# Fox keys in four half units of two k tiles, with the k tiles outside

**Trace summary.** One profiled execution on the slowest core, in us unless ns is written; L12 is line 12 of the kernel. 1 busy time (PEld: TensorE's weight loads), 2 busy tenths in 40 slices (PEclk: granted clock), 3 DMA queues, 4 the chain that ended last, 5 costly groups with the idle time before them and its releaser, 6 DMA issues.

```text
span 349.9 us, 4434 instructions; the slowest of 8 cores (337.6 to 349.9 us)
## 1 busy us (share of the span) xinstructions
PE 324.7 (93%) x1633; PEld 218.8 (63%) x1633; DVE 253.0 (72%) x349; ACT 208.6 (60%) x261; POOL 17.3 (5%) x22
## 2 busy tenths in 40 slices
PE   8799999997999998979979999978999999999991
PEld 8477875885678775746646766544545455455760
DVE  0584994957934695988958887999568876666883
ACT  2593607958532448665647765645359857385674
POOL 1005000000000000000150000000050000000000
PEclk9879999999699999999998999999899999999997
DMA  7999239942011599839994576914699999999201
GB/s 151 261 324 330 71 108 351 378 143 84 36 48 74 157 385 332 309 140 289 331 421 161 173 275 236 386 46 157 208 350 321 344 343 344 353 346 392 117 0 30
DMA packets 13024, 81.41 MB, mean 233 GB/s; under 512 B 1548, under 2 KB 1996, under 8 KB 4043
## 3 DMA queue, kind: packets, MB, share of 16 engines
q1 hardware_dynamic: 13003, 81.13, 67.5%
HBM read 80.86 MB, written 0.26 MB: 232 GB/s over the span
## 4 chain that ended last, share of the span: by engine, by line
PE 47%; DVE 26%; ACT 9%; issue 9%; DMA 6%; POOL 2%; SPq 1%; DVEq 0%; ACTq 0%; POOLq 0%
PE acc L736 7%; PE acc L737 6%; PE acc L738 6%; PE acc L909 6%; DVE w_lo L1343 5%; PE out L909 4%; DMA x_t<-xt 4%; DVE lo_h L1343 3%; ACT w_hi L1111 2%; DMA raw_x<-units 2%; PE out L1070 2%; DVE p_f L1503 2%; PE score L928 2%; PE turn L949 2%; PE score L925 2%
## 5 line engine op out<-in xcount | busy, mean ns | idle before, releaser
L1343 DVE TENSOR_TENSOR w_lo<-raw,w_hi 128x2048 fp32r<-128x2048 f32 (+1 forms) x31 | 67.6, 2184 | 20.5 <-ACT w_hi L1111 18.9
L1111 ACT ACTIVATE w_hi<-raw 128x2048 fp32r<-128x2048 f32 (+1 forms) x31 | 56.6, 1830 | 14.0 <-DMA raw<-units 8.0
L1239 ACT ACTIVATE p_f<-p_f,top 68x512 f32<-68x512 f32 x24 | 17.4, 724 | 27.5 <-DVE top L1506 27.2
L736 PE MATMUL acc<-w_hi,hw_hi 128*68 128x512 f32 x68 | 27.5, 404 | 0.0
L737 PE MATMUL acc<-w_hi,hw_lo 128*68 128x512 f32 x68 | 27.2, 400 | 0.0
L737 PE MATMUL acc<-h_hi,w_lo 128*128 128x512 f32 x62 | 25.7, 415 | 0.0
L1343 DVE TENSOR_TENSOR lo_more<-raw_more,w_hi 128x2048 fp32r<-128x2048 f32 x8 | 18.3, 2289 | 5.9 <-ACT w_hi L1111 5.4
L738 PE MATMUL acc<-w_lo,hw_hi 128*68 128x512 f32 x52 | 21.0, 403 | 0.0
L736 PE MATMUL acc<-h_hi,w_hi 128*128 128x512 f32 x46 | 19.2, 418 | 1.5 <-DVE h_lo L1431 1.5
L738 PE MATMUL acc<-h_lo,w_hi 128*128 128x512 f32 x46 | 18.7, 406 | 0.0
L928 PE MATMUL score<-w_hi,a_t 128*128 128x512 f32 x40 | 16.4, 409 | 0.0
(11 more groups left out here) (378 smaller groups left out, 794.9 us busy)
## 6 DMA issues: line engine op xcount, KB each, us to landing
raw<-units SPq DMA_DIRECT2D x39, 1024.0 KB, 12.2
raw_more<-units SPq DMA_DIRECT2D x15, 1024.0 KB, 11.7
raw_h<-units SPq DMA_DIRECT2D x8, 1024.0 KB, 12.0
raw_x<-units SPq DMA_DIRECT2D x6, 1024.0 KB, 6.6
raw_last<-units SPq DMA_DIRECT2D x2, 1024.0 KB, 10.9
x_t<-xt SPq DMA_DIRECT2D x3, 580.0 KB, 13.0
raw<-units SPq DMA_DIRECT2D x3, 512.0 KB, 10.6
w_sb<-w SPq DMA_DIRECT2D x2, 512.0 KB
```

The lines of the kernel that those rows point to most:

```text
L736: pe.matmul(to, hi, whi, start=first, stop=False)
L1111: return act.activation(dst, src, ACT.Copy, **kw)
L1239: act.activation(p, p, ACT.Exp, scale=slope(i), bias=top[:, i:i + 1], accum_out=sums[:, i:i + 1]).then_inc(exp_done, 1)
L1343: dve.tensor_tensor(lo_of(n)[:, part], raw_of(n)[:, part], hi_of(n)[:, part].bitcast(F), ALU.subtract).then_inc(w_lo_done, 1)
```

**Starting point.**

- time, median of 3 runs: 349.41 us (348.63 to 349.43)
- the profiled execution's own time: 351.69 us
- its span, slowest core (4): 349.9 us
- spans of the 8 cores: 337.6 to 349.9 us
- TensorE busy on that core: 324.7 us, 93%
- VectorE, ScalarE busy: 253.0 us (72%), 208.6 us (60%)
- read from memory: 80.86 MB, 232 GB/s over the span

**Reference program.**

```python
h = rmsnorm(x, norm_mix_g[l])
z = h @ w_in[l] + b_in[l]
(ga, gb, gc, fq, fk, fv, ff, cb, cc, cx,
 nq, nkc, nvc, nks, nvs, nkw, nvw, ng) = jnp.split(z, splits, axis=-1)
y_a = fox_attention(fq, fk, fv, ff) @ w_br_a[l]
y_b = (cb * causal_dwconv(cc * cx, sc_conv_w[l])) @ w_br_b[l]
y_c = nsa_attention(nq, nkc, nvc, nks, nvs, nkw, nvw, ng, ...) @ w_br_c[l]
mix = jax.nn.sigmoid(ga) * y_a + jax.nn.sigmoid(gb) * y_b + jax.nn.sigmoid(gc) * y_c
x = x + mix @ w_o[l]
u, v = jnp.split(rmsnorm(x, norm_ffn_g[l]) @ w_up[l], 2, axis=-1)
x = x + (jax.nn.silu(causal_dwconv(u, ffn_conv_w[l])) * v) @ w_down[l]
return rmsnorm(x, norm_final_g)
```

**Change tried.** The 512 fox columns come in four half units `("fk", i)` of two k tiles by 512 columns in place of kt0, kt1 and kt2. The order of loads is unit, two x tiles, unit, two x tiles, and so on; fv0 follows at once, ahead of the small tensors. TensorE holds four banks open (two `acc`, two `out`) and adds to all four key tiles with one k tile, then the next: high by high as soon as h_hi is there, then low by high, then high by low (`fox_keys`). The last unit goes bank by bank, with the sums of squares ahead of its fourth bank. VectorE adds the squares one tile at a time (step `add`) between the x tiles. The scaling of the four key tiles (step `scale`) and the window follow the root. There is one unit more than before, so raw slots 0 to 3 are those of fox units: fq1, fv1, kt3 and kt4 take them over, and `raw_x` is first used by kt5 (`X_SLOT_FROM`).

```diff
-KT_UNITS = ((0,), (1,), (2, 3), (4, 5), (6, 7), (8, 9))
+KT_UNITS = {3: (4, 5), 4: (6, 7), 5: (8, 9)}
+FK_UNITS = KT // 2
...
-    units = [("kt", 0), ("kt", 1), ("kt", 2), ("fv", 0), ("win", "fq", 0), ("win", "fq", 1), ("fv", 1), ("kt", 3), ("kt", 4), ("kt", 5)]
+    units = [("fk", i) for i in range(FK_UNITS)] + [("fv", 0), ("win", "fq", 0), ("win", "fq", 1), ("fv", 1), ("kt", 3), ("kt", 4), ("kt", 5)]
...
+X_SLOT_FROM = UNIT_NO["kt", 5]
...
-    steps = [("hi", 0), ("lo", 0), ("norm", 0, 2), ("sq", 0, 2), ("hi", 1), ("lo", 1), ("norm", 2, 4), ("sq", 2, 4), ("norm", 4, KT),
-             ("sq", 4, KT), ("squares", 0), ("hi", 2), ("lo", 2), ("squares", 1), ("hi", 3), ("root",), ("lo", 3)]
+    steps = [("hi", 0), ("lo", 0), ("norm", 0, 2), ("sq", 0, 2), ("hi", 1), ("lo", 1), ("norm", 2, 4), ("add", 1, 2), ("sq", 2, 4),
+             ("hi", 2), ("lo", 2), ("norm", 4, 6), ("add", 2, 4), ("sq", 4, 6), ("hi", 3), ("lo", 3), ("norm", 6, KT), ("add", 4, 6),
+             ("sq", 6, KT), ("add", 6, KT), ("sqrt_table",)]
...
+        if n == FK_UNITS - 1:
+            steps += [("root",), ("consts",)]
+        while n != FK_UNITS - 2 and highs + 1 < NU and (HI_BEFORE[highs + 1] if HI_BEFORE[highs + 1] is not None else n) <= n and highs + 1 <= n + ahead:
             highs += 1
             if not is_whole(highs):
                 steps.append(("hi", highs))
+            if n == FK_UNITS - 1 and highs == 5:
+                steps += [("scale",), ("window",), ("consts_low",)]
...
             load_unit(0)
             for i, (k, end) in enumerate(X_PARTS):
                 sp.dma_start(x_t[:, k:end, :], xt_d[:, k:end, :]).then_inc(x_loaded[i], 16)
-                if i == 1:
-                    load_unit(1)
-            load_unit(2)
+                if 0 < i < FK_UNITS:
+                    load_unit(i)
+            load_unit(FK_UNITS)
             for dst, src in ((small_f[:, :, :].rearrange("p k m -> p (k m)"), small_d), (brow[:, :], brow_d), (ffb[:, :], ffb_d),
                              (rowc[:, :], rowc_d), (sel_f[:, :], sel_d), (ident[:, :], ident_d), (fv_b[:, :], fvb_d)):
                 sp.dma_start(dst, src).then_inc(early_loaded, 16)
-            for n in range(3, RAW_SLOTS):
+            for n in range(FK_UNITS + 1, RAW_SLOTS):
                 load_unit(n)
...
-            sp.wait_ge(h_lo_done, KT + 1)
-            sp.dma_start(alibi[:, :], alibi_d).then_inc(alibi_loaded, 16)
             for n in range(RAW_SLOTS, NU):
+                if n == X_SLOT_FROM:
+                    sp.wait_ge(h_lo_done, KT + 1)
+                    sp.dma_start(alibi[:, :], alibi_d).then_inc(alibi_loaded, 16)
                 load_unit(n)
...
-                pe.wait_ge(sq_summed, 4)
+                pe.wait_ge(sq_summed, KT - 1)
...
-            def first_units():
-                for k, i in ((0, 0), (1, 0), (0, 1), *((k, i) for k in range(2, KT) for i in range(2))):
-                    c = slice(P * k, P * k + P)
-                    if (k, i) == (0, 1):
-                        pe.wait_ge(hi_done, 2)
-                        for kk in range(2):
-                            cc = slice(P * kk, P * kk + P)
-                            pe.matmul(A[1][:, :], hi_of(1)[:, cc], h_hi[:, kk, 0:SEQ], start=kk == 0, stop=False)
-                            pe.matmul(A[1][:, :], hi_of(1)[:, cc], h_lo[:, kk, 0:SEQ], start=False, stop=False)
-                        pe.wait_ge(w_lo_done, 2)
-                        for kk in range(2):
-                            pe.matmul(A[1][:, :], lo_of(1)[:, P * kk:P * kk + P], h_hi[:, kk, 0:SEQ], start=False, stop=False)
-                        continue
-                    if k == 0:
-                        pe.wait_ge(w_lo_done, 1)
-                    pe.wait_ge(h_lo_done, k + 1)
-                    op = acc3(A[i][:, :], hi_of(i)[:, c], lo_of(i)[:, c], h_hi[:, k, 0:SEQ], h_lo[:, k, 0:SEQ], k == 0, k == KT - 1)
-                    if k == KT - 1:
-                        op.then_inc(unit_done, 1)
+            def fox_keys(n):
+                banks = [kv_bank(name)[0] for name in KV_TILES[0:4]]
+                hi, lo = (part[:, 0:width(n)].rearrange("p (k m) -> p k m", m=BR_W) for part in (hi_of(n), lo_of(n)))
+                pe.wait_ge(hi_done, n + 1)
+                if n < FK_UNITS - 1:
+                    for k in range(2):
+                        kk = 2 * n + k
+                        pe.wait_ge(h_hi_done, kk + 1)
+                        for i, b in enumerate(banks):
+                            pe.matmul(b[:, :], hi[:, k, P * i:P * i + P], h_hi[:, kk, 0:SEQ], start=kk == 0, stop=False)
+                        pe.wait_ge(w_lo_done, n + 1)
+                        for i, b in enumerate(banks):
+                            pe.matmul(b[:, :], lo[:, k, P * i:P * i + P], h_hi[:, kk, 0:SEQ], start=False, stop=False)
+                        pe.wait_ge(h_lo_done, kk + 1)
+                        for i, b in enumerate(banks):
+                            op = pe.matmul(b[:, :], hi[:, k, P * i:P * i + P], h_lo[:, kk, 0:SEQ], start=False, stop=False)
+                    op.then_inc(unit_done, 1)
+                    return
+                pe.wait_ge(w_lo_done, n + 1)
+                for i, b in enumerate(banks):
+                    for k in range(2):
+                        kk = 2 * n + k
+                        pe.wait_ge(h_lo_done, kk + 1)
+                        op = acc3(b[:, :], hi[:, k, P * i:P * i + P], lo[:, k, P * i:P * i + P], h_hi[:, kk, 0:SEQ], h_lo[:, kk, 0:SEQ],
+                                  False, k == 1)
+                    if i == 2:
+                        square_sums()
+                op.then_inc(unit_done, 1)
...
-                elif kind == "squares":
-                    parts = ((0, 2, 2, sq_act, 4), (4, 6, 2, sq_act, KT), (0, 4, 2, sq_summed, 2), (0, 1, 1, sq_summed, 3))
-                    for to, add, n, signal, count in (parts[0:2], parts[2:])[step[1]]:
-                        dve.wait_ge(signal, count)
-                        dve.tensor_tensor(x_sq[:, to:to + n, :], x_sq[:, to:to + n, :], x_sq[:, add:add + n, :], ALU.add).then_inc(sq_summed, 1)
+                elif kind == "add":
+                    for k in range(step[1], step[2]):
+                        dve.wait_ge(sq_act, k + 1)
+                        if k > 1:
+                            dve.wait_ge(sq_summed, k - 1)
+                        dve.tensor_tensor(x_sq[:, 0, :], x_sq[:, 0, :], x_sq[:, k, :], ALU.add).then_inc(sq_summed, 1)
+                elif kind == "scale":
+                    for i in (2, 3, 0, 1):
+                        scale_tile(KV_TILES[i], unit_done, FK_UNITS)
...
+        if u[0] == "fk":
+            return by_k(w[:, COL["fk"]:COL["fk"] + BR_W])[:, 2 * u[1]:2 * u[1] + 2]
```

More of the change, by code:

```diff
@@ L102, in width @@
     u = UNITS[n]
-    return UNIT // 2 if u[0] == "kt" and len(KT_UNITS[u[1]]) == 1 or u[0] == "dn" and u[2] == 1 else UNIT
+    return UNIT // 2 if u[0] == "fk" or u[0] == "dn" and u[2] == 1 else UNIT
 FOX_SLOTS_FROM, NSA_SLOT_FROM, GATE_SLOT_FROM, H_SLOTS_FROM, H_SLOTS_TO = (
     UNIT_NO[u] for u in (("win", "gc0", 1), ("up", "v", 1, 0), ("up", "u", 2, 1), ("win", "cx", 1), ("wo", 0, 1)))
-LATE_SLOTS = [RAW_SLOTS, FOX_SLOTS_FROM, FOX_SLOTS_FROM + 1, FOX_SLOTS_FROM + 2, NSA_SLOT_FROM, GATE_SLOT_FROM]
+X_SLOT_FROM = UNIT_NO["kt", 5]
+LATE_SLOTS = [X_SLOT_FROM, FOX_SLOTS_FROM, FOX_SLOTS_FROM + 1, FOX_SLOTS_FROM + 2, NSA_SLOT_FROM, GATE_SLOT_FROM]
 LATE_SLOTS += [H_SLOTS_FROM + i for i in range(4)]
@@ L162, in put @@
         where.setdefault(n, []).extend(steps)
-    put(after, ("kt", 2), ("turn", "rs"))
+    put(after, ("fk", FK_UNITS - 1), ("turn", "rs"))
     put(after, ("win", "fq", 1), ("small",), ("forget",))
@@ L219, in schedule @@
         ahead, before_n = AHEAD if in_mlp else HI_SLOTS + 1, highs
-        while highs + 1 < NU and (HI_BEFORE[highs + 1] if HI_BEFORE[highs + 1] is not None else n) <= n and highs + 1 <= n + ahead:
+        if n == FK_UNITS - 1:
+            steps += [("root",), ("consts",)]
+        while n != FK_UNITS - 2 and highs + 1 < NU and (HI_BEFORE[highs + 1] if HI_BEFORE[highs + 1] is not None else n) <= n and highs + 1 <= n + ahead:
             highs += 1
@@ L230, in schedule @@
                     steps.append(("lo", lows))
-        if n == 1:
-            steps.append(("consts",))
         if u[0] in ("kt", "fv"):
             steps.append(("evac", n))
-        if u == ("kt", 2):
-            steps += [("window",), ("consts_low",)]
         steps += before.get(n, [])
@@ L254, in schedule @@
                 steps.append(("lo", lows))
-        if u[0] not in ("kt", "fv", "up"):
+        if u[0] not in ("kt", "fv", "up", "fk"):
             steps.append(("evac", n))
-        if u[0] not in ("up", "dn") and n != 1:
+        if u[0] not in ("up", "dn") and n != FK_UNITS - 2:
             while lows < min(n + HI_SLOTS - (u == ("wo", 0, 1)), NU - 1):
@@ L261, in schedule @@
                     steps.append(("lo", lows))
```

(32 more changed lines are left out.)

13 lines of the change are left out of this document (6 added, 7 removed).

**Outcome.** The edit saved 0.94% of the run time.

The changed kernel takes 346.77 us (median of 11 runs, 345.45 to 359.91) where the kernel before takes 349.41 (11 runs, 346.45 to 351.62). The ratio is 0.9906, 95% interval 0.9879 to 0.9933: faster by 0.9%. The median of the other nine runs here is 346.02. The profiled execution took 346.02 us; I had forecast 345.3.

What follows compares the result with a forecast made beforehand. The slowest core's TensorE, nearly always busy, bounds the kernel, with kt4 late behind fv1's transfer. On core 4, kt4 at 82.6 plus 260.9 gave 343.5; 6.4 off the profiled 351.69 gave 345.3 us, range 341.4 to 349.0.

Steps and rivals of the forecast that it cites:

- Start: First product to fv0: first product 0.2 us earlier on cores 4 and 2, 0.8 us wait for h_hi on core 4.
- New wait: Ahead of the rstd transposes: TensorE stands still 2.8 us for the reciprocal; fv0 starts at 37.3 on core 4.
- VectorE and later x parts: Fox units: three more additions and x parts lying 0.5 and 1.0 MB further back, both counted as nothing.
- Transfer: Load of fv1 lands during fv0; its rounding starts as fv0 ends, 48.2 us on core 4, where it was 54.93.
- the middle stage stays 43.8: From fv0's start to kt3's end: duration unchanged at 43.8 us, so kt3 ends at 81.1, 80.8 and 79.5.
- third rival: Half clock on some core after the standstill ahead of the rstd transposes: at most 3.9 us, 349.2; chance 0.06 for slower.
- with each core's own last stage: From kt4 to the end: each core keeps its earlier 260.9, 260.2 or 257.0 us, giving 343.5, 342.5 and 338.0.
- The signs: Right: fv0 near 37 us, kt4 within 2 us on all cores; wrong: half clock behind 37, last stages over 261.
- Rival (a): Last stage: cores in step share memory worse and take the gain back, all 349.4, half 347.4; chance 0.14.
- Rival (b): Fox units: TensorE waits for each pair of tiles, with clock losses on core 4, 350.7 or 348.0; chance 0.08.
- Rival (d): Whole kernel: no change, since the transfer was hidden and TensorE hardly waits, 349.4; chance 0.05.
- The rule: Fox loop: skill text wants all k tiles inside an output's loop, warning of DMA waits; profile row favours outer k, 345.3.

Runs made afterwards that it cites:

- old transfer's repeat: Changed kernel with fv1 loaded into x_t's room again, all later units behind that wait, on the third chip: 0.9916 of the kernel before.
- filled standstill: Changed kernel with ten unneeded products of 512 columns in TensorE's wait ahead of the rstd transposes: 0.9837 of before on the third chip, 1.0004 on the first.
- transfer alone: Kernel before with only new slots for fv1, kt3 and kt4, kt5 alone waiting for x_t's room: 0.9868 of before on the second chip, 0.9982 on the first.

**Why the prediction was right, and where it was not.**

The sign, the size (345.3 for 346.0 in the profiled execution, 346.8 in the median) and the place of the new wait were right; the path to the number holds two errors that nearly cancel, which is luck.

- **Start.** Nothing waits in the fox units. The 0.8 us for the third k tile did not come: its h_hi is made at 13.99 on core 4 and used near 16.7. But the first product did not come earlier either, at 11.23 and not 10.5, so that two errors cancel on core 4. (In other executions of the same order a wait of up to 0.9 us for that tile did come, on core 7 of the old transfer's repeat.) The keys end at 34.4, 34.1 and 34.1 us on cores 4, 2 and 7, where I had 34.1, 33.8 and 32.6. Core 7 is off by 1.5: its first product came at 10.92 and not at 9.81, and from there to the keys' end it took 23.1 and not 22.8.
- **New wait.** Forecast 2.8 us, measured 2.62 on all cores. fv0 starts at 37.4, 37.2 and 37.1 for 37.3, 37.0 and 35.7.
- **VectorE and later x parts.** Nothing, as forecast: on core 4 the additions end at 27.7 and the sums start at 31.8.
- **Transfer.** `w_hi` of fv1 starts as fv0 ends, on core 2 at 48.44 (47.9 forecast). Core 4 has 50.26 for 48.2.
- **The step that failed: "the middle stage stays 43.8".** It is 43.6 where the clock holds and 45.2 where the half clock follows the standstill, five cores of eight. I had that fall in the third rival, with at most 3.9 us, and left it out of the sum; it is 1.6. The filled standstill shows the cause. The stage behind it was too short as well: 1.5 us forecast, 2.1 to 2.2 measured, since TensorE waits 0.6 us for k_f, which I had ready 0.4 us ahead of kt4. With both, kt4 starts at 84.8, 83.0 and 84.5 and not at 82.6, 82.3 and 81.0.
- **The second: "with each core's own last stage".** I carried over 260.9, 260.2 and 257.0. All three cores have 259.0. The difference between cores before was no property of a core. It goes with the half-clock pieces: core 7 had one between kt4 and the tail, core 2 three; now cores 4, 2 and 7 have two each. For core 4 this error (1.9 too long) hides the other (2.2 too early), so its 343.5 met 343.8. For core 7 both have one sign, and its 338.0 missed 343.5 by 5.5 us.
- **The signs.** Of those I had named for being right, kt4 within 2 us on all cores did not come: it starts at 81.9 to 85.3. Of those for being wrong one came, half-clock stretches behind 37 us.
- **The rivals.** Rival (a), the gain given back in the last stage by shared memory, did not come on core 4, whose last stage shrank from 260.9 to 259.0. Core 7's did grow, from 257.0 to 259.0, but with the piece at 124 us that came on all cores. Rival (b) did not come. Rival (d), no change because the transfer was hidden, is refuted by the transfer alone.
- **What the sum did not see.** I added the gain of the start and that of the transfer. They do not add: the transfer alone has 0.9868, more than both together with 0.9906, and all but the transfer 0.9916. And the mean core gained next to nothing: the 1.8 us lost on core 7 was forecast, but I did not take from it that the change pays on every core what it saves on the slow ones.
- **The rule.** In the fox units the granted clock is 1.00 on all eight cores and no wait over 0.06 us stands between products. The Trainium skill (TensorE: Matmul & The Clock Gate, section Loop structure matters more than you think) warns of a long wait for DMA ahead of each matmul. I had read it as speaking against k outside; here k outside brings no such wait, so the case it warns of did not arise. The clock did fall behind the standstill after the loop, to 0.63 from 37.42 to 42.00 us.

**What to carry to other kernels.**

Where the slowest core is the metric, price each step on a slow and on a fast core: a gain on the one that is paid on the other looks like speed in the slowest span and is none in the mean. When work is reordered so that the products end all at once, count what still stands behind the last reduction: 6 products covered 1.4 of 5.2 us, 18 covered nearly all. A standstill of TensorE costs itself and, on some cores, a piece at half clock behind it, so move or cover it, or at least fill it. And read where a piece at half clock lies before counting it: some cost 1.6 us, some nothing.
